# A decoder layer on eight cores: token tiles c and 15-c for core c, with one pass over the shared keys

## The chip, the cores and the metric

The kernel runs one layer of a decoder trunk on the 8 cores of one Trainium2 chip. The cores exchange nothing: each computes the keys and values that its own 256 tokens (two tiles of 128) need, and then everything that follows for those tokens. The metric is the device time of the slowest core in microseconds (us). Every core runs the same program on its own tables and its own order of the input rows, so what differs between cores must come in as data.

## The reference

```python
h = rms_norm(x); z = h @ W_in
# A: retention, 4 heads, chunks of 128: scores * decay inside a chunk, a state from all earlier chunks
# B: gated causal convolution of width 3
# C: sparse attention, 8 heads in 2 groups of keys, RMS-normed q and k
p_cmp = masked_softmax(q @ k_cmp, cmp_end <= t)          # keys compressed over windows of 32, stride 16
imp   = p_cmp summed onto 32 blocks of 64 keys
sel   = top_k(imp + 1e4 * forced, 8)                     # 8 blocks for each query and group
o_slc = softmax over the keys of the chosen blocks
o_win = softmax over the last 256 keys
o     = g0 * o_cmp + g1 * o_slc + g2 * o_win
x = x + concat(A, B, C) @ W_out
x = x + relu(rms_norm(x) @ W_up)**2 @ W_down
```

2048 tokens, width 1024, float32. Precision is kept by splitting operands into a high and a low part (`_hi`, `_lo`) and adding three products.

## The kernel before, in words

Core c owns tiles 2c and 2c+1. Its rows are rolled so that these stand in slots 2 and 3 of 16, the two halo tiles in slots 0 and 1. Three blocks run after each other, with all engines meeting between them.

**Projection** (`projection_phase`). Eight steps n of 256 tokens, the own tiles last. In each, PE computes `kv` (the compressed branch's input, stored to DRAM), `keys` (selected keys and values) and two `ret` (retention), `spread` and `turn` (transposes), and `add_state` for the tiles of the step before. ACT makes the high parts and squares the rows for the RMS, DVE makes the low parts and normalises keys, POOL (GpSimd) makes roots, low halves of the weights and the rotated, decayed keys (`rotate`). Then the own fills follow, the list `FILLS`: 13 banks, each one product of 48 matmuls, for the window keys of 4 slots (two fills), queries, gates and the convolution's inputs. Two weight slots alternate. Before the fill of the first query block PE does `turn(OWN_STEP)`, which needs the last keys packed (`key_normalise`, `key_high`, `key_low`).

**Mixers** (`mixers_phase`). The order of PE, ACT and DVE is one list, `Plan.steps`, which each engine walks from the top, so a step that waits holds all later steps of its engine. A unit u is one (tile, group): four of them, (0,0), (0,1), (1,0), (1,1). For each unit there are: a *window* branch (`maximum`, `row`, `scores`, `values`, `lift`, `turn`, `post`), a *compressed* branch (`compressed`, `weights`, `scores`, `values`, `post`; the post of 17 small DVE instructions ends in the chosen blocks), `select` (a transpose on PE, then a copy on DVE), the *maxima* of the selected scores (16 fills of PE, each reduced by DVE from one of two banks) and the *selected group*: for each key tile `scores` (two matmuls of 512 columns, then an exponential on ACT) and `values` (a float32 product, recorded as two matmuls). A unit visits 15 or 16 key tiles, 62 in all. The work of the next unit (window, compressed, select, maxima) is merged between the tiles of the unit before by the function `merge`, in proportion to their numbers.

**Output** (`output_phase`). W_out, then W_up and W_down in 16 blocks, bound by PE from end to end. The change does not touch it beyond the row number of the residual.

Of the kernel before, what the change touches and what calls it, by code (L numbers as in the profile page):

```python
# [14 lines left out]
P = 128  # L15
# [8 lines left out]
HPG = 4  # L24
# [65 lines left out]
class Kept:  # L90


    def __init__(self, m, S, ident, conv_y):
# [6 lines left out]
        self.row_decay = m.sb("row_decay", [P, 3, RET_HEADS])  # L100
# [8 lines left out]
        self.ka_w = m.sb("ka_w", [P, GROUPS, WIN_SLOTS * P], F32R)  # L109
        self.kb_w = m.sb("kb_w", [P, GROUPS, WIN_SLOTS * P], F32R)  # L110
        self.v_w = m.sb("v_w", [P, WIN_SLOTS, GROUPS, VROWS])
        self.ret_kv = m.sb("ret_kv", [P, OWN_TILES, 2 * RW])
        self.state = m.sb("state", [P, RET_HEADS, HEAD])
# [7 lines left out]
        self.conv_in = m.sb("conv_in", [P, 3, 2, CHUNK + 2])  # L121
        self.tail_rest = 2 * slots - OWN_TILES * Z_WIDTH - 6 * (CHUNK + 2)


def projection_phase(nc, a, kept, shared, windows, kv_scratch):
# [6 lines left out]
    NC, _, KT, _ = x_chunks.shape  # L132
# [4 lines left out]
    PREFIX_TILES = 2 * OWN_STEP  # L137
    ROT_RING = 4
    ROT_W = 2 * HEAD + RET_HEADS

    with ExitStack() as stack:
        m = Space(nc, stack, "proj")
        ident = kept.ident
        x_raw, x_nat, kv_out, decayed, _, r1, r2, w_raw = shared

        w_late = m.sb("w_late", [P, 2, HK, WB])
        m.sb("tail_rest", [P, kept.tail_rest - KT * WB])
# [3 lines left out]
        neg_half = m.sb("neg_half", [P, 2 * GROUPS * OWN_TILES])  # L151
        x_hi = m.sb("xT_hi", [P, KT, 2 * CHUNK], F32R)
        x_lo = m.sb("xT_lo", [P, KT, 2 * CHUNK], F32R)
# [3 lines left out]
        sum_sq = m.sb("sum_sq", [P, 2 * NC])  # L157
        mean_sq = m.sb("mean_sq", [P, 2 * NC])
        rstd = m.sb("rstd", [P, 2 * NC])
# [7 lines left out]
        k_ssq = m.sb("k_ssq", [P, 2 * KH])  # L167
        k_mean = m.sb("k_mean", [P, 2 * KH])
        k_rstd = m.sb("k_rstd", [P, 2 * KH])

        WH = WIN_SLOTS * GROUPS
        swish_den = m.sb("swish_den", [P, OWN_TILES, RW])[:, :, :]
        flat = x_raw[:, :, :, :].rearrange("p a k c -> p (a k c)")
        kw_raw = flat[:, 0:WH * HEAD].rearrange("p (h d) -> p h d", d=HEAD)
        kw_sq = flat[:, WH * HEAD:2 * WH * HEAD].rearrange("p (h d) -> p h d", d=HEAD)
        kw_normed = flat[:, 2 * WH * HEAD:3 * WH * HEAD].rearrange("p (h d) -> p h d", d=HEAD)
        kw_pack = x_nat[:, :].rearrange("p (h c) -> p h c", c=P)
# [29 lines left out]
        bc_read = m.sem("bc_read")  # L207
        kv_sum = m.sem("kv_sum")
# [22 lines left out]
        FILLS = [(0, 0, "dve"), (0, 1, "dve"), (1, 0, "act"), (2, 0, "act"), (3, 0, "act"), (4, 0, "act"),  # L231
                 (5, 0, "dve"), (5, 1, "dve"), (6, 0, "dve"), (6, 1, "dve"), (7, 0, "dve"), (7, 1, "dve"),
                 (NOWN, 0, "act")]
# [5 lines left out]
        def w_slot(b):  # L239

            tensors, s = (kept.tail, b - 2) if 2 <= b < NKEY else (head, b % 2)
            return [t[:, s * KT * WB:(s + 1) * KT * WB].rearrange("p (k c) -> p k c", k=KT) for t in tensors]
# [4 lines left out]
        LATE = range(NKEY + 2, NKEY + NOWN, 2)  # L247
# [14 lines left out]
        def slot_free(eng, b):  # L262

            if b == NKEY:
                eng.wait_ge(kv_sum, NC)
            elif b == NKEY + 1:
                eng.wait_ge(ks_sum, NC)
            elif b > NKEY + 1:
                eng.wait_ge(own_sum, max(f for f in range(len(FILLS)) if FILLS[f][0] == b - NKEY - 2) + 1)
# [4 lines left out]
        def _(sp):  # L274
            def load_w_half(b, half):
                blk = (KEY_BLOCKS + OWN_BLOCKS)[b]
                if b == LATE[0]:
                    sp.wait_ge(ret_sum, 2 * NC)
                elif b > EARLY[-1]:

                    sp.wait_ge((w_lo_dve, w_lo_pool)[half], (b - 2 if b in LATE else through_raw(b)[-1]) + 1)
# [17 lines left out]
            def load_rows(t):  # L299
                if t >= 1:  # L300
                    sp.wait_ge(squared, t)
                at = (CHUNK_ORDER[t // 2] * 2 + t % 2) * P
                sp.dma_start(x_nat[:, :], x_rows[at:at + P, :]).then_inc(nat_loaded, 16)

            def load_rot(t):
                if t >= ROT_RING:
                    sp.wait_ge(rotated, t - ROT_RING + 1)
                at = (CHUNK_ORDER[t // 2] * 2 + t % 2) * P
                sp.dma_start(rot[:, t % ROT_RING, :], a["prefix_rotation"][at:at + P, :])\
                    .then_inc(rot_loaded[t % ROT_RING], 16)  # L310

            def store_kv(n):
                sp.wait_ge(kv_read, n + 1)
                sp.dma_start(kv_scratch[CHUNK_ORDER[n]], kv_out[:, n % 2, :, :]).then_inc(kv_stored[n % 2], 16)
# [15 lines left out]
            for n in range(NC):  # L330
                if n + 1 < NC:
                    load_x(n + 1)
                    load_rows(2 * n + 2)
                    load_rows(2 * n + 3)
                if n < OWN_STEP:
                    load_rot(2 * n)
                    load_rot(2 * n + 1)
                if n >= 1:
                    store_kv(n - 1)
                if n == NC - 2:  # L340
                    load_w(NKEY)
            store_kv(NC - 1)

# [15 lines left out]
            sp.wait_ge(k_turned, NC + 1)  # L359
# [6 lines left out]
        def _(pool):  # L366
# [21 lines left out]
            def rotate(t):  # L388
# [20 lines left out]
                nc.gpsimd.tensor_tensor(decayed[:, b, :, :], r1[:, :, :],  # L409
# [1871 lines left out]
```

## Time and profile before

| | us |
|---|---|
| runs, median (lowest, highest) | 715.41 (703.92, 777.79) |
| the profiled execution's own time | 705.87 |
| its span on the slowest core (7) | 704.1 |
| spans of the cores | 692.1 to 704.1 |
| projection steps and own fills | 0 to about 270 |
| mixers | about 270 to 488 |
| output | about 488 to 704 |

Busy in the span: PE 651.8 us (93%), DVE 325.0 (46%), ACT 257.6 (37%), POOL 209.9 (30%). PE is the matmul engine (TensorE), DVE VectorE, ACT ScalarE, POOL GpSimd, SP the engine that issues the DMAs. PEclk is the clock that TensorE was granted, as a share of 2.4 GHz; it has two levels, 0.5 (1.2 GHz) and 1. The duration of a matmul in a record contains its latency, so back to back matmuls overlap in the list, and what one costs is read from the starts.

### The profile page before, as it was taken

What the parts mean: (1) busy time and instruction counts of PE and PEld (TensorE: products, weight loads), DVE (VectorE), ACT (ScalarE), POOL (GpSimd) and SP (SyncE); (2) the same over time, 40 slices, a digit from 0 to 9 for tenths busy, and PEclk for the clock granted to TensorE, in tenths of its full rate; (3) what the DMA queues carried; (4) which work ended last, traced back from release to release, by engine and by line L of the source; (5) the groups of instructions that cost most, each with busy time, mean ns of one, the idle gap of its engine ahead of it and who ended that gap; (6) DMA issues with size and microseconds to landing.
All of it is one profiled execution on the core that took longest, in us unless ns stands there. A gap on an engine that the chain in (4) does not pass through costs nothing. (4 is left out here: it accounts for less than half of the span.)

```text
span 704.1 us, 9331 instructions; the slowest of 8 cores (692.1 to 704.1 us)
## 1 busy us (share of the span) xinstructions
PE 651.8 (93%) x3752; PEld 534.0 (76%) x3752; DVE 325.0 (46%) x546; ACT 257.6 (37%) x400; POOL 209.9 (30%) x184
## 2 busy tenths in 40 slices
PE   1899999999999998698889999996989999999997
PEld 1788998899889997565545455443889999898996
DVE  3462544353326552533663736632657343424323
ACT  4642344133223632522123434335445433334330
POOL 1662255135422525621000000000225344342522
PEclk9899999999999998668579999999899999999999
DMA  8834341433134692700000000001546646555311
GB/s 207 252 128 143 113 125 48 143 113 108 51 88 155 178 213 60 240 0 0 1 0 1 0 1 0 1 0 61 189 170 239 215 168 215 179 180 183 116 60 61
DMA packets 27019, 77.59 MB, mean 110 GB/s; under 512 B 3520, under 2 KB 10560, under 8 KB 24896
## 3 DMA queue, kind: packets, MB, share of 16 engines
q1 hardware_dynamic: 26976, 77.00, 34.4%
q8 instruction: 30, 0.49, 0.3%
q14 instruction: 13, 0.11, 0.1%
HBM read 73.84 MB, written 3.15 MB: 109 GB/s over the span
## 5 line engine op out<-in xcount | busy, mean ns | idle before, releaser
L1945 POOL TENSOR_TENSOR out_down_lo<-lasting_down_raw,out_down_hi 128x2048 fp32r<-128x2048 f32 x17 | 79.1, 4650 | 286.1 <-ACT out_down_hi L1995 286.1
L2121 PE MATMUL out_up<-out_x2T_hi,out_up_hi 128*128 128x256 f32 x256 | 72.4, 283 | 1.9 <-DVE out_x2T_lo L2064 1.9
L2121 PE MATMUL out_up<-out_x2T_hi,out_up_lo 128*128 128x256 f32 x256 | 72.4, 283 | 0.0
L2121 PE MATMUL out_up<-out_x2T_lo,out_up_hi 128*128 128x256 f32 x256 | 72.4, 283 | 0.0
L1419 ACT ACTIVATE mix_probs<-mix_score 128x512 f32<-128x512 f32 x74 | 43.9, 598 | 75.8 <-PE mix_score L1795 56.1
L1828 PE MATMUL mix_selected<-mix_probs,kept_v_s 128*66 128x512 f32 x124 | 65.4, 610 | 0.0
L1567 DVE TENSOR_REDUCE mix_part_max<-mix_maxima 128x1 f32<-128x512 f32 (+1 forms) x64 | 42.7, 673 | 38.1 <-PE mix_maxima L1751 27.2
L1995 ACT CAST out_down_hi<-lasting_down_raw 128x2048 fp32r<-128x2048 f32 x20 | 38.1, 1907 | 46.2 <-PE out_acc L2103 43.6
L730 PE MATMUL proj_ret<-kept_w_tail_hi,proj_xT_hi 128*128 128x512 f32 x128 | 52.0, 406 | 2.0 <-POOL kept_w_tail_lo L372 2.0
L730 PE MATMUL proj_ks<-proj_w_head_hi,proj_xT_hi 128*128 128x256 f32 x192 | 53.7, 280 | 0.0
L730 PE MATMUL proj_ks<-proj_w_head_lo,proj_xT_hi 128*128 128x256 f32 x192 | 53.6, 279 | 0.0
L730 PE MATMUL proj_ks<-proj_w_head_hi,proj_xT_lo 128*128 128x256 f32 x192 | 53.6, 279 | 0.0
L730 PE MATMUL proj_ret<-kept_w_tail_lo,proj_xT_hi 128*128 128x512 f32 x128 | 51.4, 402 | 0.0
L730 PE MATMUL proj_ret<-kept_w_tail_hi,proj_xT_lo 128*128 128x512 f32 x128 | 51.2, 400 | 0.0
L2121 PEld LDWEIGHTS out_up<-out_x2T_hi,out_up_hi 128*128 128x128 f32 x256 | 49.1, 192 | 2.6 <-issue 2.1
L579 DVE SCALAR_TENSOR_TENSOR proj_xT_lo<-proj_x_raw,proj_gain,proj_xT_hi 128x256 fp32r<-128x256 f32 x64 | 39.5, 684 | 24.7 <-ACT proj_xT_hi L458 24.7
L730 PE MATMUL proj_kv<-proj_xT_hi,proj_w_head_hi 128*128 128x256 f32 x128 | 37.0, 289 | 14.6 <-DVE proj_w_head_lo L571 12.2
L2075 DVE TENSOR_SCALAR out_relu<-out_up 128x512 f32<-128x512 f32 x16 | 11.1, 692 | 85.2 <-PE out_up L2121 85.2
L2103 PE MATMUL out_acc<-out_down_hi,out_f_hi 128*128 128x512 f32 x128 | 50.0, 391 | 0.0
L2103 PE MATMUL out_acc<-out_down_lo,out_f_hi 128*128 128x512 f32 x128 | 50.0, 390 | 0.0
L2103 PE MATMUL out_acc<-out_down_hi,out_f_lo 128*128 128x512 f32 x128 | 49.8, 389 | 0.0
L2121 PEld LDWEIGHTS out_up<-out_x2T_lo,out_up_hi 128*128 128x128 f32 x256 | 49.1, 192 | 0.5
(348 smaller groups left out, 1599.1 us busy)
## 6 DMA issues: line engine op xcount, KB each, us to landing
lasting_up_raw<-in_w_up_blocks SPq DMA_DIRECT2D x16, 1024.0 KB, 5.8
lasting_down_raw<-in_w_down SPq DMA_DIRECT2D x16, 1024.0 KB, 4.9
proj_x_raw<-in_x_chunks SPq DMA_DIRECT2D x16, 512.0 KB, 7.1
proj_x_nat<-in_x_rows SPq DMA_DIRECT2D x16, 512.0 KB, 4.3
proj_w_raw<-in_w_blocks SPq DMA_DIRECT2D x14, 512.0 KB, 6.0
lasting_down_raw<-in_w_out SPq DMA_DIRECT2D x4, 1024.0 KB, 6.3
proj_w_late<-in_w_blocks SPq DMA_DIRECT2D x6, 512.0 KB, 4.4
kept_w_early<-in_w_blocks SPq DMA_DIRECT2D x4, 512.0 KB, 14.5
```

What stands on the lines that cost most here:

```text
L579: sub = nc.vector.scalar_tensor_tensor(out=x_lo[:, at, c:c + CHUNK], in0=x_raw[:, half, k, :], scalar=gain[:, at:at + 1], in1=x_hi[:, at, ...
L730: mm = nc.tensor.matmul(out, left(k), right(k), start=k == 0 and n == 0, stop=k == KT - 1 and n == len(pairs) - 1)
L1419: ins = nc.scalar.activation(probs[:, p % PR, :], score_ps[n % 2][:, :], ACT.Exp)
L1567: nc.vector.tensor_reduce(dst, bank[:, 0:keys], AX_X, ALU.max).then_inc(maxima_read, 1)
L1828: mm = nc.tensor.matmul(bank[0:VROWS, :], v, probs[:, p % PR, :], start=j == tiles[0], stop=j == tiles[-1])
L1945: return sub(dn_lo[:, d % 2, :, :], dn_raw[:, d % 2, :, :], dn_hi[:, d % 2, :, :].bitcast(F32), ALU.subtract)
L1995: nc.scalar.copy(dn_hi[:, d % 2, :, :], dn_raw[:, d % 2, :, :]).then_inc(dn_hi_done, 1)
L2075: nc.vector.tensor_scalar(relu[:, :, :], ps, 0.0, None, ALU.max).then_inc(relu_done, 1)
L2103: mm = nc.tensor.matmul(acc[t * CB + c][:, :], left[:, k, rows], w[:, d % 2, k, cols], start=first and k == 0 and n == 0, stop=last and k ...
L2121: mm = nc.tensor.matmul(up_ps[n % 2][:, j * T:(j + 1) * T], w[:, n % 2, k, cols], h[:, k, :], start=k == 0 and i == 0, stop=k == KT - 1 an ...
```

## The change

Core c owns tiles c and 15-c. The slots of a core hold tiles 0 to c-1, then the tiles below 15-c without c, then c and 15-c in slots 14 and 15. The tiles above 15-c are not there at all, and tiles 0 to c-1 stand twice: a slot below 7 serves either the first tile or the second, by the core, and slots 7 to 13 serve the second. So one pass over the slots serves both tiles of a group of keys (`both(g)`): 17 tile visits for each group, 34 in all. In seven visits of each pass PE reads from a register which tile the slot serves; the registers are loaded from the table `which`.

What moves with it:
- The maxima of a first-tile unit read 2 fills of 512 keys for each head and not 4. The units come as (second tile, group 0), (first, 0), (first, 1), (second, 1), with 16, 8, 8 and 16 fills.
- The windows of units 0 and 1 both stand before the first compressed branch; those of units 2 and 3 stand inside `both(0)`, and so do all of the later compressed, select and maxima steps. `both(1)` has nothing merged into it but lifts and the convolution.
- The windows' keys: each own tile has halo tiles of its own, so two more steps of x (`HALO_STEPS`) are loaded, squared, split and projected by the window weights, one more own fill; 12 slots of window keys are turned and not 8.
- The retention state is built for two tiles in the steps (`add_state` doubles for the first 7 tiles and takes a 15th), and the update by `zk` between the tiles is gone.
- The compressed windows are added across seams by a small table (`seams`), with a transpose, a copy and two matmuls more.
- A third weight slot; the first `kv` in another order, with its low halves on DVE; and 36 matmuls on zeroed data ahead of it.

```diff
+UNITS = ((SECOND, 0), (FIRST, 0), (FIRST, 1), (SECOND, 1))
-        self.steps += merge(self.compressed(0) + self.select(0), following[HPG:])
+        self.steps += self.compressed(0) + self.select(0)
+        self.steps += merge(self.compressed(1)[:-1], self.selected_maxima(0)[:-1])
+        self.steps += self.selected_maxima(0)[-1:] + self.compressed(1)[-1:]
+        both = [self.both(g) for g in range(GROUPS)]
+        lead, rest = both[0][:2 * 9 - 1], both[0][2 * 9 - 1:]
+        self.steps += lead[:1] + merge(lead[1:], merge(self.select(1) + self.selected_maxima(1), windows[2]))
+        ahead = self.compressed(2) + self.select(2) + merge(self.selected_maxima(2), windows[3]) + self.compressed(3)
+        ahead += self.select(3) + self.selected_maxima(3)
+        self.steps += merge(rest, ahead)
...
-        FILLS = [(0, 0, "dve"), (0, 1, "dve"), (1, 0, "act"), (2, 0, "act"), (3, 0, "act"), (4, 0, "act"),
+        FILLS = [(0, HALO_STEPS[0], "dve"), (0, OWN_STEP, "dve"), (1, OWN_STEP, "act"), (0, HALO_STEPS[1], "dve"),
+                 (2, OWN_STEP, "act"), (3, OWN_STEP, "act"), (4, OWN_STEP, "act"),
...
+            halo_columns(0)
+            take_scales()
+            take_halo_scales(0)
             w_low(NKEY + 1)
             key_normalise(OWN_STEP)
             key_low(OWN_STEP)
...
+            for _ in range(IDLE_PRODUCTS):
+                nc.tensor.matmul(turn_ps[:, :], idle[:, 0:P], idle[:, :], start=True, stop=True)
...
                 own(f)
                 if f == 1:
+                    spread_halo(0)
                     turn(OWN_STEP)
+                    add_state(PREFIX_TILES - 1)
+                if f == 3:
+                    spread_halo(1)
...
-            link(nc.gpsimd.memset(zk[:, :, :, 0:HEAD], 0.0))
...
+            pe.wait_ge(which_in, 16)
+            tile_of = [nc.tensor.value_load(which[0:1, slot:slot + 1], min_val=0, max_val=OWN_TILES - 1)
+                       for slot in range(EITHER)]
             for step in plan.steps:
```

The new functions that the prediction speaks of:

```python
def take_halo_scales(i):
    dve.wait_ge(bc_sum, HALO_STEPS[i] + 1)      # set by spread_halo(i) on PE
    nc.vector.tensor_copy(rstd_bc[:, i * SEG:i * SEG + 2], bc_ps[:, i * 2:i * 2 + 2]).then_inc(scales_read, 1)
    dve.wait_ge(scales_read, i + 1)

def spread_halo(i):
    n = HALO_STEPS[i]
    pe.wait_ge(rstd_done, n + 1)                # the root of the halo step's rows, by ACT's squares and POOL
    if i == 0:
        pe.wait_ge(bc_read, NC)
    t = 2 * n + 1
    nc.tensor.matmul(bc_ps[:, 2 * i:2 * i + 2], rstd[:, t:t + 1].to_broadcast([P, P]), ident[:, P - 2:],
                     start=True, stop=True).then_inc(bc_sum, 1)
```

**DVE between the last projection step and the own fills.** Before, `key_normalise` (L593, L594) and `key_low` (L604) follow the low half of a weight block (L571) at once:

```order
L624 TENSOR_REDUCE proj_k_ssq<-proj_k_sq 128x4 [waits proj_k_rstd_done,proj_dve_done]
L571 TENSOR_TENSOR proj_w_head_lo<-proj_w_raw,proj_w_head_hi 128x1024 [waits proj_w_hi_done]
L593 TENSOR_TENSOR proj_k_normed<-proj_k_raw,proj_k_rstd 128x256 [waits proj_k_rstd_done,proj_k_packed]
L594 TENSOR_TENSOR proj_k_normed<-proj_k_normed,kept_k_gains 128x256 [waits proj_dve_done]
L604 TENSOR_TENSOR proj_k_pack<-proj_k_normed,proj_k_pack 128x4x64 [waits proj_k_high]
```

Now (line numbers of the changed kernel) the copy of the halo's scales stands ahead of them, and it waits for `bc_sum`, which PE's `spread_halo(0)` sets:

```order
L708 COPY proj_rstd_bc<-proj_rstd_bc 128x128 [waits proj_dve_done]
L714 COPY proj_rstd_bc<-proj_bc 128x2 [waits proj_bc_sum,proj_dve_done]
L625 TENSOR_TENSOR proj_w_head_lo<-proj_w_raw,proj_w_head_hi 128x1024 [waits proj_w_hi_done,proj_scales_read]
L656 TENSOR_TENSOR proj_k_normed<-proj_k_raw,proj_k_rstd 128x256 [waits proj_k_rstd_done,proj_k_packed]
L657 TENSOR_TENSOR proj_k_normed<-proj_k_normed,kept_k_gains 128x256 [waits proj_dve_done]
L667 TENSOR_TENSOR proj_k_pack<-proj_k_normed,proj_k_pack 128x4x64 [waits proj_k_high]
```

PE issues `spread_halo(0)` behind the second own fill and right ahead of `turn(OWN_STEP)`, which reads `k_pack`.

**PE at the end of the changed plan's first pass.** The selected scores and values of `both(0)` (L1971, L1972, L2006) between compressed branch 3 (L1879 to L1985), `select(3)` (L1930) and its maxima (L1916):

```order
L1951 MATMUL mix_score<-lasting_ident,mix_cmp_weights 128x128 x4
L1971 ISA
L1971 MATMUL mix_score<-consts_qa,kept_ka_s 128x512
L1972 REGISTER_ALU
L1972 MATMUL mix_score<-mix_qb,kept_kb_s 128x512
L1985 MATMUL mix_front<-consts_cmp_v,mix_probs 128x96 x4
L1930 MATMUL mix_front<-lasting_ident,mix_selection 128x128
L2006 ISA
L2006 MATMUL mix_both<-mix_probs,kept_v_s 66x512
L1916 MATMUL mix_maxima<-kept_ka_s,consts_qa 128x512 x3
```

In the plan before, many tiles of the running unit stood between such steps; here the transpose of `select` follows the compressed values directly, and one tile's values follow it.

## Rows read from the trace of the kernel before

**Rows 1.** Busy time by stretch, us (count), granted clock, DMA share, GB/s.
```profile
core 7: us, PE busy (x) PEld busy (x) DVE busy (x) ACT busy (x) POOL busy (x), PEclk, DMA share, GB/s
...
32.00:212.00 180.00, 179.89 (x1153) 162.05 (x1154) 75.88 (x151) 60.24 (x123) 72.18 (x106) 0.99 0.33 106
212.00:270.00 58.00, 57.82 (x494) 57.62 (x493) 30.38 (x34) 22.08 (x33) 19.39 (x9) 0.98 0.67 166
...
356.00:488.00 132.00, 122.84 (x447) 63.74 (x447) 65.82 (x159) 50.16 (x97) 0.00 (x0) 0.97 0.00 1
```

**Rows 2.** The timeline, PE in the last selected group: start, duration, instruction.
```profile
467.57 0.80 PE L1793 MATMUL mix_score<-consts_qa,kept_ka_s 97*128 97x512 f32 x1
...
482.17 0.80 PE L1793 MATMUL mix_score<-consts_qa,kept_ka_s 97*128 97x512 f32 x1
...
485.63 0.47 PE L1836 MATMUL mix_selected<-lasting_ident,mix_lifted_selected 66*128 66x66 f32 x4 [0.67 <-ACT mix_lifted_selected L1402]
```

**Rows 3.** The page's groups: instruction xcount, busy us, mean ns, idle before.
```profile
L1567 DVE TENSOR_REDUCE mix_part_max<-mix_maxima 128x1 f32<-128x512 f32 (+1 forms) x64 | 42.7, 673 | 38.1 <-PE mix_maxima L1751 27.2
```

**Rows 4.** Groups of PE by shape, the same columns.
```profile
L803 PE MATMUL proj_state<-kept_ret_kv,proj_decayed_keys 128*128 128x128 f32 x56 | 7.4, 275 | 0.0
...
L1707 PE MATMUL mix_prep<-kept_ret_kv,consts_zk 128*128 128x64 f32 x16 | 4.1, 348 | 0.0
```

**Rows 5.** The timeline of unit 0's compressed branch, from its start to its maxima.
```profile
322.19 0.43 PE L1715 MATMUL mix_front<-consts_ident_bf,consts_cmp_mask 128*128 128x512 bf16 x1 [1.64 <-DVE lasting_mixed L1631]
...
324.01 0.73 PE L1793 MATMUL mix_score<-consts_qa,kept_ka_w 97*128 97x512 f32 x1
...
328.43 0.98 PE L1783 MATMUL mix_score<-lasting_ident,mix_cmp_weights 128*128 128x128 f32 x4
...
331.06 1.88 PE L1828 MATMUL mix_selected<-mix_probs,kept_v_w 128*66 128x512 f32 x4
331.26 0.17 DVE L1595 TENSOR_SCALAR mix_den<-mix_cmp_sum 128x4 f32<-128x4 f32 x1 [5.86 <-PE mix_front L1824]
...
335.55 0.33 PE L1762 MATMUL mix_front<-lasting_ident,mix_selection 128*128 128x128 f32 x1 [2.61 <-DVE mix_selection L1623]
...
336.82 0.66 PE L1751 MATMUL mix_maxima<-kept_ka_s,consts_qa 96*128 96x384 f32 x1 [0.69 <-DVE consts_qa L1577]
```

**Rows 6.** Busy time by stretch around the clock's fall and rise, columns as in rows 1.
```profile
332.00:336.00 4.00, 1.39 (x8) 0.49 (x6) 2.98 (x14) 0.58 (x1) 0.00 (x0) 1.00 0.01 2
336.00:340.00 4.00, 3.31 (x14) 2.61 (x13) 2.76 (x7) 0.00 (x0) 0.00 (x0) 0.50 0.02 4
...
360.00:364.00 4.00, 3.06 (x14) 1.40 (x13) 1.39 (x3) 1.04 (x2) 0.00 (x0) 1.00 0.00 0
```

**Rows 7.** The timeline at the start of the mixers.
```profile
270.77 9.46 PE L1649 MATMUL mix_selected<-cmp_kvT,cmp_w 128*128 128x272 f32 x32 [0.95 <-PEq L141]
...
272.39 0.89 SPq L1264 DMA_DIRECT2D consts_cmp_v<-in_overlap  x2
...
281.60 0.78 ACT L1340 COPY mix_later<-mix_selected 64x272 f32<-64x272 f32 x2
```

**Rows 8.** DMA issues: count, KB each, median us from issue to landing.
```profile
proj_x_nat<-in_x_rows SPq DMA_DIRECT2D x16, 512.0 KB, 4.3
...
mix_w<-in_cmp_w SPq DMA_DIRECT2D x1, 64.0 KB, 3.2
...
kept_row_decay<-in_row_decay SPq DMA_DIRECT2D x1, 6.0 KB, 1.9
```

**Rows 9.** The timeline between the last projection step and the second own fill's end.
```profile
212.43 1.23 DVE L571 TENSOR_TENSOR proj_w_head_lo<-proj_w_raw,proj_w_head_hi 128x1024 fp32r<-128x1024 f32 x1 [9.00 <-ACT proj_w_head_hi L446]
...
217.01 0.43 DVE L604 TENSOR_TENSOR proj_k_pack<-proj_k_normed,proj_k_pack 128x256 fp32r<-128x256 f32 x1 [0.47 <-ACT proj_k_pack L485]
...
217.75 0.28 PE L730 MATMUL proj_ks<-proj_w_head_hi,proj_xT_hi 128*128 128x256 f32 x1
...
223.19 0.60 PE L815 MATMUL proj_turn<-lasting_ident,proj_k_pack 128*128 128x128 f32 x4
```

More of the change, by code:

```diff
@@ L930 @@
           "read output", "output sums")
-COMPRESSION = ("first 0", "first 1", "later half", "bias", "exp", "silu", "second", "block rows", "squares", "normalise", "pack", "keys")
+COMPRESSION = ("first 0", "first 1", "later half", "seams", "bias", "exp", "silu", "second", "block rows", "squares", "normalise", "pack", "keys")
 FILLS = [piece[5:] for piece in PIECES if piece.startswith("fill")]
 DVE_FILLS = ("scores", "output")
+FREE = 2 * (2 + EITHER)
 def merge(a, b):
@@ L969, in __init__ @@
-        self.steps += merge(self.compressed(0) + self.select(0), following[HPG:])
-        maxima = self.selected_maxima(0)
-        early = self.window(2)[:2]
-        first = self.compressed(1)
-        self.steps += merge(first[:-1], maxima[:-1]) + early + maxima[-1:] + first[-1:]
-        for u in range(units):
-            i, g = divmod(u, GROUPS)
-            keys = self.key_tiles(u, SLC)
-            own = [("scores", u, SLC, keys[0])]
-            for before, j in zip(keys, keys[1:]):
-                own += [("scores", u, SLC, j), ("values", u, SLC, before)]
-            ahead = self.window(u + 2) + self.compressed(u + 2) if u + 2 < units else [("compress", 0, "convolution")]
-            ahead = [s for s in ahead if s not in early]
-            self.steps += own[:1]
-            if u >= 1:
-                self.steps += [("turn", u - 1, SLC), ("post", u - 1, SLC)]
-            self.steps += own[1:5]
-            if u + 1 < units:
-                self.steps += self.select(u + 1)
-                ahead = merge(self.selected_maxima(u + 1), ahead)
-            self.steps += merge(own[5:] + [("values", u, SLC, keys[-1]), ("lift", u, SLC)], ahead)
@@ L1148, in mixers_phase @@
         maxima_ps = [m.ps(f"maxima{b}", [P, BANK]) for b in range(2)]
-        selected_ps = [m.ps(f"selected{b}", [P, BANK]) for b in range(2)]
+        both_ps = m.ps("both", [P, OWN_TILES, BANK])
+        selected_ps = [both_ps[:, i, :] for i in range(OWN_TILES)]
         front_ps = m.ps("front", [P, BANK])
@@ L2181, in shape_tables @@
     causal = np.where(rel >= 0, 0, MASKED)
-    beyond = np.where((rel < 0) & (start > 0), 0, MASKED)
-    before = np.full((P, P), 0 if start > 0 else MASKED)
+    beyond = [np.where((rel < 0) & (tile >= HALO_TILES), 0, MASKED) for tile in own_tiles(core)]
+    before = np.full((P, P), 0 if core > 0 else MASKED)
+    slot_of = {t: slot for slot, t in enumerate(order)}
+    seams = np.zeros((GROUPS, SLOTS, GROUPS, SLOTS))
+    for slot in range(core, SLOTS):
+        if order[slot] + 1 in slot_of:
+            seams[range(GROUPS), slot_of[order[slot] + 1], range(GROUPS), slot] = 1
     t_blk = (own // SLC_LEN)[:, None]
```

659 lines of the change are left out of this document (406 added, 253 removed).

## Prediction

> **What bounds the kernel now.** I read the busy time by stretch first. In the projection steps PE works 179.9 of 180 us, in the own fills 57.8 of 58, both at the full clock [rows 1], and the output after 488 is as dense. So there each instruction more on PE is time more, and each new wait too, since nothing hides it. The mixers are looser: from 356 to 488, the selected groups, PE works 122.8 of 132 us [rows 1]. Second, the timeline of the last group: eleven key tiles in 482.17 - 467.57 = 14.60 us, 1.327 us each [rows 2], which is PE's own pace; the group ends with the last lifted values at 485.63. Third, the groups by cost: DVE reduces a bank of maxima in 0.673 us, 64 of them [rows 3]. Fourth, one compressed branch from its first product to the maxima behind it: 322.19 to 336.82, 14.6 us, in which DVE alone holds 331.26 to 335.55 (4.3 us) between PE's values and the transpose of the selection [rows 5]. That chain is long and has little of PE's work in it; in the groups it lies today among the tiles of the unit before. Fifth, the clock by stretch: after four microseconds with 1.39 of PE's work it falls to 0.5 (1.2 GHz) and is back at 1.00 only by 360 [rows 6].
>
> **Start.** The low halves of the first block go from POOL to DVE, where such a product takes 1.23 us [rows 9]; two of them sooner than on the busier engine is about 2.5 us. The 36 products on zeros lie before the data arrive and cost nothing while that cover holds; without it they are a few microseconds. I take **-2.5**, from -5 to 0.
>
> **Projection steps.** `add_state` gets 32 products more. The 56 of before are busy 7.4 us [rows 4], 0.13 each with their latency; 32 x 0.13 = 4.2, with overlap less. **+3.6**, from 3 to 4.2; PE has no gap to put them in.
>
> **Own fills, work.** One fill of 48 products: 223.19 - 217.75 = 5.44 us [rows 9]. Four transposes more and two spreads, by the same instruction's size (four of 128 columns take 0.60 with latency) about 1.0. **+6.5**.
>
> **Own fills, new waits.** Before, DVE makes the keys' pack from 212.43 to 217.01 + 0.43 = 217.44, 5.0 us, and PE asks for it at 223.19 [rows 9]: 5.7 us early, so nothing is seen. Now DVE's `take_halo_scales(0)` stands ahead of the weight block's low half and of the whole pack, and waits for `bc_sum`, which PE sets only behind its second own fill, directly before `turn(OWN_STEP)`. So the 5.0 us that lay under a fill lie bare: the turn waits about 5 (a little less if ACT's high halves are ready, hence 4 to 6). Queued behind the waiting DVE instruction are the low half, the pack and the readings of the banks, and PE's fills wait for them. Second, `spread_halo(1)` needs the last halo tile's root, its square, and that the single row buffer be loaded once more, at 4.3 us from issue to landing [rows 8]; three fills are hardly enough, 1.5. Third, a weight block whose slot comes free through the same chain, 1.5. Bounds: 0 if all is early, 12 if each is a full load or pack. I take 5 + 1.5 + 1.5 - 1 for what overlaps = **+7**. A wait of five microseconds is longer than the emptiness that took the clock down [rows 6]; some 3 us of work at half speed behind it costs **+1.5**.
>
> **Mixers, start.** Today PE's first compress products run from 270.77 for 9.46 us, to 280.2 [rows 7]. Now the whole list of PE stands behind seven register loads, and these behind `which_in`. That table is fifth of SP's issues; the fifth place was issued at 272.39 [rows 7], and a small table lands 1.9 to 3.2 us later [rows 8]: 275.6. No row shows a register load. Below it is nothing, above it is a small transfer, 1.9 [rows 8]; I take 0.5, as the engine reads its own memory and starts no transfer, so 3.5 for seven, to 279.1, and the 9.46 end at 288.6. ACT's copy stood at 281.60, behind casts that are then long done; now it comes at about 289.0, +7.4. The seams' transpose, copy and two products add 1.2 in line. **+8.6**, from 5 (free loads) to 18.5 (1.9 each). The Trainium skill ("DMA: Bandwidth & Descriptors", Latency and other measured facts) puts the floor of a tensor_load at about 600 ns; by it the seven would be 4.2 and the term 9.3. No row here shows it.
>
> **Mixers, up to the first group.** Window 1 lay inside the first compressed branch: 324.01 to 328.43 is its work, then 1.88 of values and one more tile's scores [rows 5], together 7 us; it now stands open before the branch. Against it: the branch without it is about 12.8 and not 14.6 (-1.8), the 16 products by `zk`, 4.1 us busy [rows 4] of which 2.6 show at their pace, fall away, and the two early window maxima leave this stretch (-1.1). 7 - 1.8 - 2.6 - 1.1 = **+1.5**, from 0 to 5.
>
> **Selected groups.** 62 tiles become 34: 28 x 1.327 = 37.2 [rows 2]; 16 fills of maxima fewer on PE, of 512 columns, the size that two products of a tile share with the values, about 0.24 each: 3.8. That is -41. But the covers go too. Compressed branches 2 and 3, both windows, the selections and the maxima must now fit into `both(0)`, 17 tiles, of which 9 lie ahead with unit 1's maxima, and the last eight are strung over two branches of 12.8 each. What comes back: DVE's 4.3 in each of two branches, with one tile at most against it, +8; the other steps of ACT and DVE in them, +1; unit 3's 16 maxima, DVE-bound at 16 x 0.673 = 10.8 [rows 3] against 3.8 of maxima and two tiles on PE, +4; the ALU and ISA instructions of the register tiles, +1; and the clock: two falls like that of [rows 6], each holding 1.2 GHz over 24 us of which PE worked most, would be 10 each if PE were the bound throughout; as half of it lies beside waits on DVE I take +7 for both. -41 + 8 + 1 + 4 + 1 + 7 = **-20**, from -10 (clock 20, waits as above, some overlap) to -30. `both(1)` is dense: 17 tiles, 22.6 us.
>
> **Sum.** -2.5 + 3.6 + 6.5 + 7 + 1.5 + 8.6 + 1.5 - 20 = +6.2. The profiled execution took 705.87 (span 704.1, 1.8 around it), so 712. It lies below the median of the runs shown, 715.41, whose highest is far off. What a measurement can tell from no change is about 2%, 14 us: below 692 is faster, above 720 slower.
>
> **Rivals.**
> 1. *As summed*, 712, by itself 702 to 720. Chance 0.45.
> 2. *The plan loses nothing.* ACT and DVE run ahead in their lists, so PE finds the selection and the maxima ready, and the clock stays up: then the 20 us given back in the groups are not, 712 - 20 = 692, and with the pack's chain a little shorter 690. For it: in the last group PE keeps 1.327 per tile with ACT's exponentials in between [rows 2]. Against it: the list is walked in order, and `select(3)` follows the compressed values directly. Chance 0.2.
> 3. *The clock stays at 1.2 GHz*, the slower side: if after the first bare branch PE's activity never suffices before the next wait, all of the second half of `both(0)` and part of `both(1)` run at half speed. Place: from branch 2 on. Price: PE's work there is some 13 + 22.6; at half speed half of it bare and the last pass whole is up to 29, less the 7 counted and less what DVE hides: +18, 730. It decides from 8 us of extra work at 1.2 GHz. For it: even with 3.31 of 4 us busy the clock stood at 0.50 for 24 us [rows 6]. Against: it did come back among sparser work. Chance 0.2. The Trainium skill ("TensorE: Matmul & The Clock Gate", Part 1) says the same from the other side: the default state is throttled, and activity releases it; [rows 6] agrees with 0.50 after 1.39 of 4 us.
> 4. *Register loads cost like transfers*, 1.9 each: +9.8 on the start of the mixers, 722. For it: nothing shows that they are cheap. Chance 0.15.
>
> **How the numbers follow.** The time is that of the likeliest, 712. Rival 2 gives faster 0.2; the first gives the same, and rivals 3 and 4 slower, 0.35. The range goes from rival 2's 692 to 732, a little above rival 3's 730; below it lies half of rival 2, above it half of rival 3, 0.2 in all.
>
> **What the profile after would show.** PE's turn of the own keys idle for 4 to 6 us behind DVE's pack. The first compress product about 8 us after the masks' issue and not 0.2, with the register loads' spacing in between. `zk` gone, the values' group down from 62 tiles to 34. PE waiting 3.5 to 4.4 us on the selection in `select(2)` and `select(3)`, then 0.67 per maximum on DVE. PEclk 0.5 behind each. The stretch from the first selected tile to the last lift is 110 us and not 130. The prediction is wrong if that stretch saves 30 or more (rival 2), if the clock is at 0.5 in `both(1)` (rival 3), or if the mixers' first product is later than 283 (rival 4).

## The result, and the profile after

The changed kernel takes 734.59 us in the median (729.55 to 736.74); the ratio to the kernel before is 1.042, interval 1.032 to 1.052. It is slower, where 712 (692 to 732) and "no change" were forecast. The ratio is taken from the executions of each kernel in the chip's faster state. In the profiled execution four of the eight cores had a lower clock for a time, told of at the end; the stages below are therefore read on core 0, which did not, and whose span went from 698.3 to 726.4 us.

The stages of core 0, busy time by stretch, columns as in [rows 1]. Before:

```profile
210.50:268.40 57.90, 57.90 (x492) 57.88 (x491) 30.38 (x34) 22.04 (x32) 19.39 (x9) 0.97 0.66 167
268.40:269.80 1.40, 0.45 (x3) 0.38 (x3) 0.00 (x0) 0.66 (x3) 0.17 (x2) 0.50 0.00 0
269.80:315.20 45.40, 36.31 (x193) 28.00 (x193) 23.43 (x52) 17.80 (x34) 25.53 (x35) 0.83 0.37 114
315.20:328.40 13.20, 10.05 (x42) 5.66 (x42) 5.90 (x21) 4.24 (x13) 2.55 (x4) 0.80 0.00 1
328.40:347.40 19.00, 16.80 (x51) 11.14 (x51) 13.97 (x31) 2.67 (x10) 0.00 (x0) 0.50 0.00 1
347.40:476.90 129.50, 122.17 (x443) 63.12 (x444) 64.63 (x154) 50.17 (x97) 0.00 (x0) 0.97 0.00 1
```

And after, the same six stages: own fills; from there to the first compress product; to the first compressed branch; that branch; unit 0's maxima; the selected groups to the last lift:

```profile
213.10:288.80 75.70, 68.39 (x553) 67.83 (x552) 34.79 (x52) 28.27 (x45) 27.62 (x18) 0.95 0.57 152
288.80:299.00 10.20, 0.26 (x3) 0.19 (x3) 4.44 (x4) 2.04 (x6) 8.58 (x10) 0.50 0.36 101
299.00:353.80 54.80, 42.01 (x196) 30.10 (x197) 18.32 (x49) 19.36 (x36) 16.37 (x26) 0.78 0.22 77
353.80:368.10 14.30, 5.82 (x23) 4.67 (x23) 5.15 (x19) 2.09 (x9) 1.64 (x3) 0.50 0.00 0
368.10:386.90 18.80, 15.77 (x46) 10.34 (x46) 13.42 (x27) 2.67 (x10) 0.00 (x0) 0.50 0.00 1
386.90:506.50 119.60, 102.64 (x335) 54.31 (x335) 50.14 (x130) 33.68 (x69) 0.00 (x0) 0.75 0.00 1
```

A stage's length splits into three: work at full clock (PE busy times PEclk), what the clock adds (busy times 1 - PEclk), and idle time (length less busy). The split of busy time is rough, good to about 2 us, since PEclk is a mean over the whole stretch with its waits. That gives:

| stage, core 0 | forecast | measured | of it work | clock | idle |
|---|---|---|---|---|---|
| start and steps, to 210.5 / 213.1 | +1.1 | +2.6 | | | |
| own fills | +15.0 | +17.8 | +8.8 | +1.7 | +7.3 |
| gap to the first compress product | +8.3 | +8.8 | | | +9.0 |
| to the first branch; branch 0; unit 0's maxima | +1.8 | +10.3 | -3.0 | +3.5 | +9.9 |
| selected groups | -20 | -9.9 | -41.5 | +22.0 | +9.6 |
| all stages | +6.2 | +29.6 | | | |

(The gap is 8.3 of the forecast's 8.6; the other 0.3 stands in the next row. The rest of the span gives back 1.5.) Two rows hold 18.6 of the missing 23.4.

Three lines carry the removed work. The first two are the values, from the pages of the slowest core: 124 records for 62 tiles before, 68 for 34 tiles after. The third is DVE's maxima after, to be held against [rows 3]:

```profile
L1828 PE MATMUL mix_selected<-mix_probs,kept_v_s 128*66 128x512 f32 x124 | 65.4, 610 | 0.0
```

```profile
L2006 PE MATMUL mix_both<-mix_probs,kept_v_s 128*66 128x512 f32 x68 | 41.4, 701 | 0.0
```

```profile
L1720 DVE TENSOR_REDUCE mix_part_max<-mix_maxima 128x1 f32<-128x512 f32 x48 | 32.2, 689 | 33.1 <-PE mix_maxima L1916 19.8
```

So 28 tiles and 16 maxima went as said. One value product is longer, 701 ns on average and not 610, though nothing about it changed: it ran at the lower clock more often. Where, the four-microsecond stretches of the first pass show:

```profile
420.00:424.00 4.00, 1.38 (x4) 0.22 (x2) 3.17 (x14) 0.00 (x0) 0.00 (x0) 0.50 0.01 2
424.00:428.00 4.00, 3.77 (x14) 2.56 (x14) 2.40 (x4) 0.60 (x1) 0.00 (x0) 0.50 0.00 0
...
440.00:444.00 4.00, 4.00 (x16) 2.01 (x15) 1.38 (x2) 1.09 (x2) 0.00 (x0) 1.00 0.00 0
444.00:448.00 4.00, 3.55 (x25) 2.47 (x23) 1.85 (x7) 1.76 (x3) 0.00 (x0) 1.00 0.00 0
448.00:452.00 4.00, 1.32 (x8) 0.78 (x7) 0.86 (x2) 1.94 (x9) 0.00 (x0) 1.00 0.01 4
452.00:456.00 4.00, 1.62 (x9) 1.37 (x8) 1.95 (x7) 0.65 (x2) 0.00 (x0) 0.59 0.00 0
456.00:460.00 4.00, 2.01 (x4) 0.83 (x5) 2.35 (x11) 0.00 (x0) 0.00 (x0) 0.50 0.00 0
...
476.00:480.00 4.00, 2.72 (x8) 1.38 (x7) 1.35 (x4) 0.00 (x0) 0.00 (x0) 0.50 0.00 0
480.00:484.00 4.00, 4.00 (x18) 2.35 (x18) 1.42 (x6) 2.72 (x5) 0.00 (x0) 0.57 0.00 0
484.00:488.00 4.00, 4.00 (x14) 1.99 (x13) 1.29 (x5) 2.00 (x4) 0.00 (x0) 1.00 0.00 0
```

Branch 2 lies from 412 to 424, branch 3 from 447 to 458. The clock falls inside each, at 415 and at 453, and stays at 0.50 for 24 and for 30 us, the second time through all of unit 3's maxima. The two branches, the two stretches at the low clock, four microseconds of the maxima, and the second pass:

```profile
411.00:424.00 13.00, 7.77 (x31) 4.51 (x29) 4.68 (x19) 3.15 (x11) 0.00 (x0) 0.66 0.00 1
447.00:458.00 11.00, 3.94 (x25) 3.13 (x23) 4.47 (x18) 2.59 (x10) 0.00 (x0) 0.76 0.01 1
415.00:439.00 24.00, 19.72 (x54) 11.52 (x55) 9.63 (x27) 4.57 (x11) 0.00 (x0) 0.50 0.00 0
453.00:483.40 30.40, 23.39 (x51) 11.26 (x51) 16.26 (x40) 3.53 (x6) 0.00 (x0) 0.50 0.00 0
464.00:468.00 4.00, 3.61 (x7) 1.44 (x6) 2.27 (x5) 0.00 (x0) 0.00 (x0) 0.50 0.00 0
481.00:506.00 25.00, 24.79 (x81) 12.08 (x80) 8.48 (x25) 11.82 (x21) 0.00 (x0) 0.95 0.00 1
```

The waits of branch 3 in the timeline of PE:

```profile
450.90 0.63 PE L1951 MATMUL mix_score<-lasting_ident,mix_cmp_weights 128*128 128x128 f32 x4 [2.68 <-ACT mix_cmp_weights L1547]
...
452.20 1.61 PE L1985 MATMUL mix_front<-consts_cmp_v,mix_probs 128*128 128x96 f32 x8 [0.19 <-ACT mix_probs L1572]
457.99 0.47 PE L1930 MATMUL mix_front<-lasting_ident,mix_selection 128*128 128x128 f32 x1 [4.18 <-DVE mix_selection L1776]
```

And the waits of PE on core 0, longest in total first (us, times, longest):

```profile
PE mix_front L1930 <- DVE mix_selection L1776: 11.0, 3, 4.2
PE mix_both L1802 <- issue: 9.9, 1, 9.9
PE mix_score L1951 <- ACT mix_cmp_weights L1547: 7.3, 3, 2.7
...
PE proj_ks L818 <- issue: 3.7, 1, 3.7
...
PE proj_turn L929 <- DVE proj_k_pack L667: 3.3, 1, 3.3
```

The second is the mixers' start behind the table and the registers; the trace has no releaser for a register load and calls it issue. The wait of 3.7 is at a later own fill, and the last is the own keys' turn.

### The profile page after: what moved, and what is told of

Its sections match the earlier page's. It is cut to its first block and busy times, and to the rows that moved or that the text cites. A ratio compares the mean times of both kernels' runs of the same rounds, so it can differ in the third digit from the quotient of the medians.

```text
span 734.7 us, 9359 instructions; the slowest of 8 cores (720.0 to 734.7 us)
## 1 busy us (share of the span) xinstructions
PE 661.0 (90%) x3745; PEld 547.6 (75%) x3745; DVE 319.7 (44%) x551; ACT 254.4 (35%) x401; POOL 216.6 (29%) x195
## 5 line engine op out<-in xcount | busy, mean ns | idle before, releaser
L632 DVE SCALAR_TENSOR_TENSOR proj_xT_lo<-proj_x_raw,proj_gain,proj_xT_hi 128x256 fp32r<-128x256 f32 x80 | 49.4, 684 | 24.6 <-ACT proj_xT_hi L505 24.6
L818 PE MATMUL proj_ks<-proj_w_head_hi,proj_xT_hi 128*128 128x256 f32 x176 | 51.3, 291 | 4.8 <-POOL proj_w_head_lo L419 3.9
L1574 ACT ACTIVATE mix_probs<-mix_score 128x512 f32<-128x512 f32 x46 | 27.2, 598 | 73.5 <-PE mix_score L1972 55.5
L818 PE MATMUL proj_ks<-proj_w_head_lo,proj_xT_hi 128*128 128x256 f32 x176 | 51.0, 290 | 0.0
L818 PE MATMUL proj_ks<-proj_w_head_hi,proj_xT_lo 128*128 128x256 f32 x176 | 50.9, 289 | 0.0
L2299 PEld LDWEIGHTS out_up<-out_x2T_hi,out_up_lo 128*128 128x128 f32 x256 | 49.9, 195 | 0.0
L1720 DVE TENSOR_REDUCE mix_part_max<-mix_maxima 128x1 f32<-128x512 f32 x48 | 32.2, 689 | 33.1 <-PE mix_maxima L1916 19.8
L2213 DVE TENSOR_TENSOR out_up_lo<-lasting_up_raw,out_up_hi 128x2048 fp32r<-128x2048 f32 x16 | 39.4, 2461 | 13.8 <-ACT out_up_hi L2165 13.8
## 6 DMA issues: line engine op xcount, KB each, us to landing
proj_w_late<-in_w_blocks SPq DMA_DIRECT2D x8, 512.0 KB, 10.2
```

The costliest lines, as they stand in the source:

```text
L632: sub = nc.vector.scalar_tensor_tensor(out=x_cols(x_lo, n, at), in0=x_raw[:, half, k, :].rearrange("p (s c) -> p s c", s=OWN_TILES), scala ...
L818: mm = nc.tensor.matmul(out, left(k), right(k), start=k == 0 and n == 0, stop=k == KT - 1 and n == len(pairs) - 1)
L1574: ins = nc.scalar.activation(probs[:, p % PR, :], score_ps[n % 2][:, :], ACT.Exp)
L1720: nc.vector.tensor_reduce(dst, bank[:, 0:keys], AX_X, ALU.max).then_inc(maxima_read, 1)
L2213: nc.vector.tensor_tensor(up_lo[:, n % 2, :, :], up_raw[:, n % 2, :, :], up_hi[:, n % 2, :, :].bitcast(F32), ALU.subtract).then_inc(up_lo_ ...
L2299: mm = nc.tensor.matmul(up_ps[n % 2][:, j * T:(j + 1) * T], w[:, n % 2, k, cols], h[:, k, :], start=k == 0 and i == 0, stop=k == KT - 1 an ...
```

## The experiments

Each ran beside the kernel before on its chip (medians 701.7, 703.7 and 704.7 us); ratios are to it, and the changed kernel's is 1.042 (1.032 to 1.052), not measured again beside them. Of the single mends only runs 1 and 2 have an interval wholly below that one; for runs 3, 4, 5, 6, 9 and 10 the whole time alone can't be told from the changed kernel's, and there the trace decides.

**1. Filling the waits with products that nobody reads**, 47 of them in branches 2 and 3. Their results land in a bank of the maxima that is free.

```diff
+                elif kind == "select" or kind in ("scores", "values") and step[2] == CMP:
+                    keep(maxima_done, KEEP.get((kind, u), 0))
...
+            def keep(done, n):
+                if n:
+                    pe.wait_ge(maxima_read, done)
+                for _ in range(n):
+                    nc.tensor.matmul(maxima_ps[done % 2][:, :], ident_bf[:, :],
+                                     ident_bf[:, :].unsqueeze(1).to_broadcast([P, HPG, P]), start=True, stop=True)
```

> The changed kernel with 47 products of 512 columns that nobody reads, put on TensorE ahead of its waits in compressed branches 2 and 3 and their selections (9, 2 and 9; 10, 1 and 16). Theory A (the clock): the selected groups lost 20 us more to the clock than before (granted 0.50 in two thirds of the first pass), because the waits of the two branches take it down. Then with the waits filled the clock stays up, the stretch from the first selected tile to the last lift falls from 120 us to 103 to 108, and the whole from 730 to 713 to 720. Theory B (bare latency): what counts is that ACT's and DVE's chains lie open, and the clock only makes PE busier for the same end; then the filler saves under 3 us, or costs some.

Ratio 1.0251 (1.0205 to 1.0296), about 12 us less. The groups on core 0:

```profile
384.40:492.00 107.60, 97.91 (x382) 50.47 (x382) 49.94 (x130) 33.58 (x69) 0.00 (x0) 0.95 0.00 1
```

107.6 us and not 119.6, though PE does 16 us more work (97.9 x 0.95 = 93.0 at full clock, against 77.0). The clock's part fell from 25.7 to 4.9. Over the eight cores the groups take 104.6 to 108.3 us, against 115.8 to 120.4. Theory A holds: nothing of ACT and DVE changed, and work was only added, so it was the clock that cost these 12 us, not the bare latency. The split overstates what the clock is worth in time: 21 us less of it bought 12.

**2. Filling them with real tiles.**

```diff
+        pass_0 = iter(both[0])
+        take = lambda tiles: [next(pass_0) for _ in range(2 * tiles)]
+        self.steps += [next(pass_0)]
+        self.steps += merge(take(3), merge(self.select(1) + self.selected_maxima(1), windows[2]))
+        for u, (a, b, c) in ((2, (2, 1, 2)), (3, (2, 0, 2))):
+            branch = self.compressed(u)
+            self.steps += branch[:2] + take(a) + branch[2:3] + take(b) + branch[3:] + take(c) + self.select(u)
+            if u == 2:
+                self.steps += merge(take(1), merge(self.selected_maxima(2), windows[3]))
+        self.steps += merge(list(pass_0), self.selected_maxima(3))
```

> The changed kernel with the 17 tiles of the first pass dealt out by hand: 5 pairs of scores and values inside compressed branch 2 and 4 inside branch 3, at PE's waits, 3 beside unit 1's maxima, 1 beside unit 2's and 3 beside unit 3's. Same work. Theory A (the clock): the waits are filled by real work, so both the idle time (17 us) and the clock's loss (24 us) of the groups shrink: the stretch falls from 120 to 97 to 105 us, the whole from 730 to 708 to 716. Theory B (bare latency): the idle time alone shrinks, by 8 to 10 us, to 720 to 722. Theory C (too little cover): the tiles that now fill the branches are missing beside the 16 maxima of unit 3, which DVE binds at 0.69 each, and the gain is under 4 us.

Ratio 1.0251 (1.0219 to 1.0283), again 12 us less.

```profile
389.90:495.90 106.00, 91.48 (x335) 49.11 (x335) 50.01 (x130) 33.46 (x69) 0.00 (x0) 0.90 0.00 1
```

The same 335 products in 106.0 us. Idle time went from 17.0 only to 14.5, the clock's part from 25.7 to 9.2: the sum of the waits hardly shrank, but the clock is down for about 10 and 7 us only and not for 24 and 30. Theory A holds, though the gain is a little under what it named (97 to 105 us, 708 to 716). Theory C, that the maxima of unit 3 would miss their tiles, fell.

**3. The register loads moved into a wait.**

```diff
-            pe.wait_ge(which_in, 16)
-            tile_of = [nc.tensor.value_load(which[0:1, slot:slot + 1], min_val=0, max_val=OWN_TILES - 1)
-                       for slot in range(EITHER)]
             for step in plan.steps:
                 kind, u = step[0], step[1]
+                if step == ("select", 0):
+                    pe.wait_ge(which_in, 16)
+                    tile_of = [nc.tensor.value_load(which[0:1, slot:slot + 1], min_val=0, max_val=OWN_TILES - 1)
+                               for slot in range(EITHER)]
```

> The changed kernel with the wait for the table and the seven register loads moved from the head of PE's list to right ahead of the transpose of the first selection, where PE waits 4.2 us for DVE. If table and loads are what keeps PE idle from the block's start (9.6 to 9.9 us against 0.9 before), the first compress product comes 8 to 9 us earlier; the loads, some 3.5 us, fit into the wait. The whole falls by 7 to 9 us, to 721 to 723. If something behind the start is bound otherwise (the query chain on DVE and ACT, ready at about 282.4 in the kernel before, 12 us after the block's start), only 4 to 6 us are saved. If a load costs far more than 0.5 us, the selection's wait grows.

Ratio 1.0332 (1.0273 to 1.0390), 6 us less by the ratio, under the 7 to 9 expected. From the last own product to the first compress product it is 1.3 us again on all cores, and not 10.2, so the gap is table and loads. In the selection's wait the loads are not seen:

```profile
PE mix_front L1931 <- DVE mix_selection L1776: 11.1, 3, 4.2
```

**4. The halo's scales behind the pack.**

```diff
-            take_halo_scales(0)
             w_low(NKEY + 1)
             key_normalise(OWN_STEP)
             key_low(OWN_STEP)
+            take_halo_scales(0)
```

> The changed kernel with DVE's copy of the halo's scales placed behind the pack of the own keys, not ahead of the weight block's low half. Theory A: PE's 3.3 us of idle time ahead of the turn of the own keys go, and with them the low clock behind it (about 1 us): 3.5 to 5 us faster, 725 to 727. Theory B: the wait was cover for the following one (the row reload and spread_halo(1), 3.7 us of idle at the fourth fill on core 0), which grows by as much: no change within 1 us.

Ratio 1.0363 (1.0324 to 1.0401), which alone can't be told from 1.042. The trace can: the wait of 3.3 us ahead of the turn is gone, and the own fills, from the first product to the last, take 68 to 73 us over the eight cores, against 75 to 77 on the four undisturbed cores (0, 1, 4 and 5) of the changed kernel. On core 0 the later wait grew from 3.7 to 4.3, on core 1 two of 2.9 together became one of 1.8: theory A, with a little of B on one core.

**5. Window 1 back inside the first compressed branch.**

```diff
-        window = windows[0][:HPG] + windows[1][:HPG] + windows[0][HPG:] + windows[1][HPG:]
+        window = windows[0][:HPG] + windows[1][:HPG] + windows[0][HPG:]
...
-        self.steps += self.compressed(0) + self.select(0)
+        self.steps += merge(self.compressed(0) + self.select(0), windows[1][HPG:])
...
-            return (front_ps, front_ps, prep_ps, prep_ps)[u]
+            return (front_ps, selected_ps[FIRST], prep_ps, prep_ps)[u]
```

> The changed kernel with window 1's scores, values and lift back inside the first compressed branch, as before the change (its sums go to a bank that the first pass opens later). Theory A: the window stood bare, about 7 us of PE's work, and the branch's waits (8.5 us of idle time in 14.2) hold it for nothing: the stretch from the first compress product to the first maxima falls from 69 us to 61 to 64, the whole by 5 to 7, to 722 to 725. Theory B: with the window inside, the branch gets longer by as much, since its steps on ACT and DVE queue behind the window's (before, 13.1 to 14.8 us with it): under 2 us.

Ratio 1.0323 (1.0272 to 1.0374), 7 us less by the ratio.

```profile
301.60:344.80 43.20, 34.37 (x178) 26.46 (x179) 17.07 (x44) 16.63 (x32) 15.22 (x24) 0.79 0.32 98
344.80:356.90 12.10, 8.45 (x41) 4.60 (x41) 5.76 (x21) 4.36 (x13) 2.55 (x4) 1.00 0.00 0
356.90:375.30 18.40, 15.32 (x46) 10.15 (x46) 14.27 (x31) 2.67 (x10) 0.00 (x0) 0.52 0.00 1
```

The three stretches take 73.7 us and not 87.9: 11.6 less ahead of the branch, 2.2 less in it, 0.4 in the maxima. With the window inside, the branch is not longer but shorter here, because the clock stays at 1.00 and not at 0.50; on cores 6 and 7 it took 14.5 us and was not. Theory A, at twice its size. On this core 14 us were saved and in the whole 7: the time is that of the slowest core, here core 2, where the stretch ahead of the branch took 47.8 us and not 43.2.

**6. Unread products in the first branch only** (9, 2 and 16 ahead of its two waits and its selection, by the same `keep`).

> The changed kernel with unread products of 512 columns on TensorE ahead of the waits of the first compressed branch and its selection only (9, 2 and 16). Clock theory: the branch itself is as long, 14 us, but the clock is up behind it, and the stretch of unit 0's maxima, 18.8 us with 7.9 lost to the clock, falls to 12 to 15 us (DVE's 16 reductions alone are 11): the whole falls by 4 to 6 us. Rival: those maxima are bound by DVE anyway, and nothing changes (within 1 us).

Ratio 1.0324 (1.0268 to 1.0379). By the ratio that is 7 us less; the stages show less than that. On core 0 the maxima behind the branch take 16.7 us and not 18.8, at a clock of 0.69:

```profile
370.40:387.10 16.70, 12.81 (x46) 8.51 (x46) 13.30 (x27) 2.67 (x10) 0.00 (x0) 0.69 0.00 1
```

2 us of the 4 to 6: the clock rose in the branch, at 363, and fell again within the maxima, at 377; their own waits on DVE are short but many.

**7. All of it together**: 2, 4 and 5, the loads moved to the wait behind the seams, unread products (9, 6, 6) ahead of selections 0, 2 and 3.

> The changed kernel with everything that helped by itself: tiles dealt into branches 2 and 3, register loads in the wait behind the seams, the halo's scales behind the pack, window 1 inside branch 0, and unread products ahead of the selections 0, 2 and 3 (9, 6 and 6). If the parts add: 730 - 13 - 7 - 4 - 6 - 5 = 695, a little under the kernel before (702 on this chip). If the clock's and waits' parts overlap: 700 to 705.

691.91 us, ratio 0.9854 (0.9802 to 0.9906): 1.5% under the kernel before, which is clear of the noise but less than the 2% that the prediction asks of "faster", and 3 us better than the sum of the parts. So the mends add, and the change with these waits filled is worth about 10 us. Core 0, own fills and groups:

```profile
211.80:279.10 67.30, 65.35 (x553) 64.92 (x552) 34.71 (x51) 28.40 (x45) 28.47 (x19) 1.00 0.67 171
...
355.90:464.70 108.80, 97.78 (x346) 51.59 (x346) 49.90 (x130) 33.68 (x69) 0.00 (x0) 0.87 0.00 1
```

**8. The kernel before with 11 unread products** ahead of its first selection.

> The kernel before with 11 unread products of 512 columns ahead of its first selection, where PE waits 2.6 us and the clock falls for 24 us. Clock theory: the stretch of unit 0's maxima (19.1 us, 8.4 lost to the clock) falls to 13 to 15, the whole by 4 to 6 us, 0.6 to 0.9%. Rival (DVE binds the maxima): nothing within 1 us.

Ratio 1.0013 (0.9974 to 1.0053): no gain. The maxima took 17.6 us and not 19.0, the branch ahead of them 14.7 and not 13.2:

```profile
318.20:332.90 14.70, 13.75 (x53) 7.68 (x53) 5.87 (x21) 4.24 (x13) 2.55 (x4) 0.77 0.00 1
332.90:350.50 17.60, 15.08 (x51) 9.85 (x51) 13.89 (x30) 2.67 (x10) 0.00 (x0) 0.57 0.00 1
```

A miss of the clock theory in its simple form: the wait was filled, 13.75 of 14.7 us were busy, and the clock fell all the same behind it. So there the one wait alone doesn't decide; that the maxima with their gaps are enough is argued from this and not shown. Why it falls there was not settled.

**9. A weight block ahead of the last row reload**, and the second spread a fill later.

```diff
             load_rows(2 * NC + 2)
+            load_w(NKEY + 3)
             load_rows(2 * NC + 3)
...
-                if f == 3:
+                if f == 4:
                     spread_halo(1)
```

> The changed kernel with the fourth own weight block issued on SP ahead of the last row reload, which waits for ACT's square, and the second spread of the halo one fill later. Theory A: the weight block was late because it queued behind the reload (the 1 to 3.7 us of PE's idle time ahead of the fills that follow the fourth): these go, the own fills end 2 to 4 us earlier, the whole 726 to 728. Theory B: the block's way through ACT and DVE is what is late, and nothing changes (within 1 us).

Ratio 1.0383 (1.0339 to 1.0427), not to be told from 1.042. The later waits are 2.35 us on cores 0, 1 and 5, where they were 4.0, 2.9 and 2.8 in sum: moved and a little smaller, not gone. Inconclusive.

**10. No products on zeros at the start** (`IDLE_PRODUCTS` 0).

> The changed kernel without the 36 products on zeros at its start. If they bring something, it is the clock of the first products that compute: kv(0) at 1.2 GHz takes up to 5.7 us longer, hidden by the data's arrival or not. Theory A: the start is bound by the loads and the splitting (the first retention product is at 29.5 to 32.3 with them, at 29.8 to 32.1 in the kernel before), so nothing changes within 1 us. Theory B: 2 to 4 us slower.

Ratio 1.0382 (1.0337 to 1.0426). The first retention product starts at 27.7 to 31.9 us over the cores, with them at 29.5 to 32.3, so it is no later without them. They bring nothing.

**11. The kernel of run 7 without its unread products.**

> The kernel with all mends together, without its unread products. If the dealing of the tiles alone keeps the clock up enough, it is within 1.5 us of 692. If the fillers matter, it is 3 to 6 us slower.

Ratio 0.9878 (0.9823 to 0.9932), against 0.9854: with the tiles dealt out, the kernel with fillers can't be told from that without. On core 0 the groups take about 106 us without them and 109 with.

**12. Each register loaded twice.**

```diff
-                       for slot in range(EITHER)]
+                       for slot in list(range(EITHER)) * 2][:EITHER]
```

> The changed kernel with each of the seven registers loaded twice at the head of PE's list: the idle time ahead of the first compress product (9.6 to 9.9 us) grows by seven loads. At 0.5 us each: 13.2. At the 1.9 of rival 4: 23. At nothing: unchanged, and the whole 9 us would be the table's way.

With two runs it has no ratio, and only the wait is read. On core 5 the wait ahead of the first compress product, with seven loads and with fourteen:

```profile
PE mix_both L1802 <- issue: 9.5, 1, 9.5
```

```profile
PE mix_both L1802 <- issue: 14.1, 1, 14.1
```

Over cores 0, 1, 5 and 7 it grew by 5.2, 6.2, 4.6 and 4.5: 5.1 for seven, 0.73 each; over all eight cores by 4.5, 0.65 each. So of 9.6 about 5 are loads and the rest, some 4.5, is the table's way, if a second load costs what the first did.

## Why the prediction was wrong, point by point

- **What bounds the kernel.** Right: PE and its waits. The weakness was in sight, the clock of [rows 6].
- **Start, -2.5.** Mis-sized: the first retention product starts at 29.5 to 32.3 us over the cores, 30.7 in the mean, and in the kernel before at 29.1 to 33.3, 31.4 in the mean. On core 0 it is 1.2 us sooner. Run 10 shows that the products on zeros change nothing.
- **Steps, +3.6.** In a step eight products more take 1.71 - 0.81 = 0.9 us in the trace, as costed. 28 of the 32 lie in the steps, about 3.1; the last four stand in the own fills. With the 1.2 of the start that leaves +1.9 of the +2.6 measured for both, against +1.1 forecast; the other 0.7 stays open.
- **Own fills, work, +6.5.** Mis-sized: +8.8. A fill of 48 products of 256 columns takes 5.68 us and not 5.45, at full clock in both; the changed kernel has seven of these, so that is 1.6 of the missing 2.3, and the four products of `add_state` are another 0.45. The fills of the convolution and the gates hardly differ. (A bank of the convolution takes 24 products and not 48, so the 13 banks of before are ten times 48.) What slows the seven is not known.
- **Own fills, waits and their clock, +7 and +1.5.** Right in sum, +7.3 idle and +1.7 clock, and partly by luck: the turn waited 3.3 (forecast 5, from 4 to 6), the later fills 4.0 on core 0, and 2.9 and 2.8 on cores 1 and 5 (forecast 2 after the overlap). Run 4 shows the first part's cause, run 9 leaves the second's open.
- **Mixers, start, +8.6.** Right in size, +8.8, with the parts a little off: a load 0.73 us and not 0.5, the table 4.5 and not 4.8. The Trainium skill's floor of about 600 ns for a tensor_load ("DMA: Bandwidth & Descriptors", Latency and other measured facts) was nearer than the 0.5 taken.
- **Up to the first group, +1.5.** Failed: +10. Two steps are wrong. The first is "the branch without it is about 12.8 and not 14.6": no row gave the 12.8, and bare the branch took 14.3 at a clock of 0.50; with the window inside, 12.1 at 1.00 (run 5). On core 0 it was 13.2 before, so +1.1 stands where -1.8 was forecast. The second is the 7 for the window ahead of the branch: run 5 gives 11.6, of which by the split 5.6 are work, 2.0 clock and 4.0 idle. The forecast priced the work and took no wait of the window's own.
- **Selected groups, -20.** Failed, by the step "I take +7 for both" falls of the clock; the -9.9 measured is the near end of its own bounds, -10 to -30. The work fell by 41.5 (forecast 41) and the idle time grew by 9.6 (forecast 13, for the waits of both branches and the maxima), but the clock took 22.0. It was halved in the forecast because it would lie beside waits on DVE; it did not, since at 0.50 PE itself was the bound: unit 3's maxima ran from 459.4 to about 479, 20 us where DVE needs 11, with PE busy 3.6 of each 4 us. Runs 1 and 2 show it: 12 us back with the waits filled, by idle products as by real tiles.
- **Rivals.** Rival 3 had the mechanism and, in the main, the place: 1.2 GHz from branch 2 on, and its price of 18 against the 15 found, but a chance of 0.2. In part it is wrong: the clock came back between the branches, from 439 to 453, and again in the first tiles of `both(1)`, whose last 25 us ran at 0.95, so its sign did not show. Rival 4 fell (0.73 and not 1.9 each). Its sign did show, the first product at 299 and not by 283, but the sign was set wrongly: it left out the 16 us that the forecast itself put ahead of the mixers. Rival 2, the plan loses nothing, fell: PE waited 4.2 us for each of two selections.
- **The range** reached 732, from the groups alone. The missing 8.5 us ahead of the groups stood in no rival.

## What to carry to other kernels

Work that is taken away from beside a chain of small steps is worth its own time less what it covered, and less what the clock then takes: the chain's waits come bare, and TensorE does part of what is left at 1.2 GHz (here by the split 41 us saved, 10 given back as waits and 22 as clock; filling the waits got 12 back). When a pass shrinks, deal what is left of it into the waits by hand rather than by proportion: the same products in another order were 12 us. And a branch can cost less with work in it than without, if the work keeps the clock up (12.1 us against 14.3 on core 0 in run 5).

## What was not expected of the hardware

- The granted clock has a third value here. In the profiled execution cores 2, 3, 6 and 7 ran at 0.81 from 237 us to the end of the own fills, with PE busy nearly all the time; core 7:

```profile
240.00:264.00 24.00, 22.03 (x164) 21.66 (x163) 12.62 (x13) 9.45 (x14) 9.09 (x7) 0.81 0.55 182
264.00:288.00 24.00, 24.00 (x184) 24.00 (x182) 13.18 (x16) 9.24 (x15) 8.03 (x3) 0.81 0.90 181
```

  Core 0 is at 1.00 from 264 to 284. The value is that of a rule of the Trainium skill ("TensorE: Matmul & The Clock Gate", Seeing it yourself: a peak-current limit takes a whole die to 13/16 once three of its cores run dense products). The trace differs in where it applies: two cores of each die and not a whole one, and none in the projection steps, where all eight are as dense at 1.00.
- Over the 16 maxima behind the first branch the clock falls to 0.50 even where the branch ahead was kept busy (means of 0.69 in run 6 and 0.57 in run 8 on core 0).
- A register load by TensorE costs about 0.7 us (0.65 to 0.73, run 12) and shows as no instruction in the trace.
